# A hybrid mLSTM and state-space trunk: first head group reordered, head masks on VectorE, head output transposed amid the last unit

**Profiler page.** The page is one execution under the profiler, slowest core; times in us unless marked ns, Lnnn a source line. Parts: engine busy times, 40 slices in busy tenths (PEclk is TensorE's granted clock), DMA queues, the critical chain, the costliest instruction groups (busy, mean ns, idle before and its releaser), DMA issues.

```text
span 1603.7 us, 24707 instructions
## 1 busy us (share of the span) xinstructions
PE 1561.5 (97%) x9778; PEld 1381.9 (86%) x9778; DVE 1035.5 (65%) x1269; ACT 810.3 (51%) x1161; POOL 147.9 (9%) x150
## 2 busy tenths in 40 slices
PE   7999999999999999999999999989999999999997
PEld 6888898899989978888888888979999999788886
DVE  5545479788787545454665455888788865555446
ACT  6444484665655344444564445655656533544444
POOL 1000003133130000000000000123132100000000
PEclk9999999999999999999999999999999999999999
DMA  8655544455445556555565555435544465465551
GB/s 259 194 185 183 176 140 110 128 174 152 145 132 192 201 164 205 189 183 185 174 196 184 183 184 157 132 108 156 181 132 139 150 210 190 150 208 193 183 184 66
DMA packets 245079, 270.94 MB, mean 169 GB/s; under 512 B 12560, under 2 KB 226152, under 8 KB 245012
## 3 DMA queue, kind: packets, MB, share of 16 engines
q1 hardware_dynamic: 239504, 266.90, 52.8%
q10 hardware_dynamic: 5364, 2.98, 0.7%
q0 software_dynamic: 144, 0.15, 0.0%
HBM read 268.94 MB, written 1.05 MB: 168 GB/s over the span
## 4 chain that ended last, share of the span: by engine, by line
PE 40%; issue 31%; DVE 17%; ACT 8%; POOL 1%; DMA 1%; ACTq 0%; DVEq 0%; SPq 0%; POOLq 0%
PE bank L1409 11%; PE bank L1439 9%; PE bank L1441 9%; PE bank L1440 9%; DVE w_lo L847 6%; ACT w_hi L504 3%; DVE xcv L1066 2%; DVE zs L1117 1%; ACT R_lo L602 1%; DVE xcv L1063 1%; DVE bcv L1066 1%; PE bank L1815 1%; DVE xin L1052 1%; PE bank L1483 1%; ACT R_hi L602 1%
## 5 line engine op out<-in xcount | busy, mean ns | idle before, releaser
L847 DVE TENSOR_TENSOR w_lo<-w_raw,w_hi 128x2048 fp32r<-128x2048 f32 x248 | 577.9, 2333 | 307.0 <-ACT w_hi L504 306.9
L504 ACT ACTIVATE w_hi<-w_raw 128x2048 fp32r<-128x2048 f32 x248 | 472.9, 1912 | 186.5 <-PE bank L1441 114.2
L1409 PE MATMUL bank<-u_hi,w_hi 128*128 128x256 f32 x1152 | 329.0, 286 | 12.3 <-DVE w_lo L847 12.3
L1409 PE MATMUL bank<-u_lo,w_hi 128*128 128x256 f32 x1152 | 323.3, 281 | 0.0
L1409 PE MATMUL bank<-u_hi,w_lo 128*128 128x256 f32 x1152 | 323.3, 281 | 0.0
L1439 PE MATMUL bank<-w_hi,ha_hi 128*128 128x512 f32 x704 | 279.2, 397 | 3.1 <-DVE w_lo L847 2.1
L1441 PE MATMUL bank<-w_hi,ha_lo 128*128 128x512 f32 x704 | 275.3, 391 | 0.0
L1440 PE MATMUL bank<-w_lo,ha_hi 128*128 128x512 f32 x704 | 274.6, 390 | 0.0
L1409 PEld LDWEIGHTS bank<-u_hi,w_hi 128*128 128x128 f32 x1152 | 219.4, 190 | 17.4 <-DVE w_lo L847 8.9
L1409 PEld LDWEIGHTS bank<-u_lo,w_hi 128*128 128x128 f32 x1152 | 220.2, 191 | 1.2
L1409 PEld LDWEIGHTS bank<-u_hi,w_lo 128*128 128x128 f32 x1152 | 220.5, 191 | 0.0
(11 more groups left out here) (276 smaller groups left out, 2362.9 us busy)
## 6 DMA issues: line engine op xcount, KB each, us to landing
w_raw<-in_w_ffn_dram SPq DMA_DIRECT2D x262, 512.0 KB, 4.3
w_raw<-in_w_in_dram SPq DMA_DIRECT2D x160, 512.0 KB, 4.9
w_raw<-in_w_branch_b_dram SPq DMA_DIRECT2D x32, 512.0 KB, 4.5
w_raw<-in_w_branch_a_dram SPq DMA_DIRECT2D x16, 512.0 KB, 4.4
w_raw<-in_w_out_dram SPq DMA_DIRECT2D x16, 512.0 KB, 3.8
w_raw<-in_w_ple_gate_dram SPq DMA_DIRECT2D x16, 512.0 KB, 4.5
y_feat<-in_w_ple_dram ACTq DMA_DIRECT2D x2, 1024.0 KB, 5.0
h<-in_x_dram SPq DMA_DIRECT2D x2, 512.0 KB, 5.5
```

Source lines behind the costliest of these rows:

```text
L504: a_.activation(whi[slot][:, :, :], raw[slot][:, :, :], ACT.Copy).then_inc(sem["w_hi"], 1)
L847: v_.tensor_tensor(wlo[slot][:, :, :], raw[slot][:, :, :], whi[slot][:, :, :].bitcast(F32), ALU.subtract).then_inc(sem["w_lo"], 1)
L1409: i = mm(o, w[slot][:, k, cs], x[:, k, :], start=(k + q == 0 and not seeded), stop=(k == KD - 1 and q == 2 and not seeded), skip_group_che ...
```

**Old kernel.**

- median of 3 runs: 1605.79 us (1605.76 to 1606.98)
- the profiled execution: 1605.45 us, span 1603.7 us
- TensorE (PE) busy: 1561.5 us, 97%
- VectorE (DVE) busy: 1035.5 us, 65%
- ScalarE (ACT) busy: 810.3 us, 51%
- GpSimd (POOL) busy: 147.9 us, 9%
- mean granted TensorE clock: 0.993
- mean memory traffic: 169 GB/s

**Task.**

```python
u = rmsnorm(h, g_mix[i])
proj = u @ w_in[i]
q, k, v, o_pre, i_pre, f_pre, z, xbc, dt_raw, gate_pre = split(proj)
ha = mlstm_chunkwise(q, k, v, i_pre + b_igate, f_pre + b_fgate)     # 4 heads, q and k 128 wide, v 256 wide
ha = rmsnorm(ha, g_mlstm_head) * sigmoid(o_pre)
xs, bm, cm = split(silu(causal_dwconv(xbc, conv_w, conv_b)))
dt = softplus(dt_raw + dt_bias)                                     # 32 heads in 4 groups of 8
yb = ssd_chunked(xs, dt, -exp(a_log), bm, cm)
#   decay = exp(masked differences of cumulative dt*a), per head
#   y = (cb * decay) @ (x * dt) + (cc @ state) * exp(acs)
yb = rmsnorm((yb + xs * d_skip) * silu(z), g_ssm_out)
g_a, g_b = split(sigmoid(gate_pre))
h = h + (g_a * (ha @ w_branch_a) + g_b * (yb @ w_branch_b)) @ w_out
```

**Patch.** In the first group, the softplus of the gates comes before `step(1)`, its small matmuls stand at the middle of their unit rather than at three quarters, `M4` is written by ScalarE (four rows instead of 128), and the mask products go from GpSimd to VectorE. `step(9)`, which is `step(0)` of the next group, comes before the closing steps in the first group; in later groups it stands where it was. In later groups TensorE transposes the head output at three quarters of unit GA instead of before it, and ScalarE copies the values before its last convolution tanh. In all groups but the last, ScalarE writes `R_lo` of the next group before `ha_hi`.

```diff
@@ GpSimd
-                pool.wait_ge(sem["cbm_done"], G + 1)
-                for c in range(NC):
...
+                if not first:
+                    pool.wait_ge(sem["cbm_done"], G + 1)
+                    for c in range(NC):
...
@@ ScalarE
                     if first:
+                        step(0)
                         act.wait_ge(sem["rms_ready"], lay * 4 + 2)
...
                         values()
+                        row_scale(lay, 1)
                         act.wait_ge(sem["row_bcast"], 1)
                         a_.activation(e_a[:, :], row_all[:, lay, 40:72], ACT.Exp).then_inc(sem["ea_ready"], 1)
-                        step(0)
-                        row_scale(lay, 1)
-                        step(1)
                         act.wait_ge(sem["x_abs"], lay + 1)
                         a_.activation(sp_b[:, :, :], sp_a[:, :, :], ACT.Exp, scale=-1.0).then_inc(sem["sp_exp"], 1)
+                        step(1)
                         step(2)
...
                         decay(0)
+                        act.wait_ge(sem["rm_ready"], lay + 1)
+                        for e in range(MH):
+                            i = a_.activation(M4[:, e, :], r_m[:, :], ACT.Copy, scale=ident[0:MH, e:e + 1])
+                        i.then_inc(sem["m4_ready"], 1)
...
                     else:
-                        step(0)
                         step(1)
...
                         decay_from_start()
+                        values()
                         tanh_conv(2, xcv[:, 2:4, :])
                         transposed_copies()
-                        values()
                         step(5)
...
+                    if first:
+                        step(9)
                     if not last:
...
                             part_of(R_hi, dA_hi, g + 1, 0, half)
+                        act.wait_ge(sem["y_done"], G + 1)
+                        for half in range(2):
+                            part_of(R_lo, dA_lo, g + 1, 0, half).then_inc(sem["r_built"], 1)
                     act.wait_ge(sem["ha32_ready"], G + 1)
...
+                    if not first:
+                        step(9)
@@ VectorE
+                    def heads_weighed():
+                        for c in range(NC):
+                            dve.wait_ge(sem["exp_done"], G * 4 + (2 * c + 2))
+                            v_.tensor_tensor(seg[:, c, :, :], seg[:, c, :, :],
+                                             cbm[:, c, :].unsqueeze(1).broadcast_to([P, EH, P]), ALU.mult)\
+                                .then_inc(sem["m_ready"], 1)
+                        dve.wait_ge(sem["acs_exp"], G * 2 + 2)
+                        v_.tensor_tensor(cs[:, :, :], cs[:, :, :], bcv[:, 1, P:2 * P].unsqueeze(1).broadcast_to([P, EH, P]),
+                                         ALU.mult).then_inc(sem["cs_ready"], 1)
+
                     if first:
...
+                        softplus_gates(lay)
                         step(1)
-                        softplus_gates(lay)
                         step(2)
...
                         weighted_inputs()
+                        heads_weighed()
                         gate_half(0)
...
                     step(8)
+                    if first:
+                        step(9)
...
                     evac(GA, gate_a[:, bass.ds(g * 2, 2), :])
+                    if not first:
+                        step(9)
@@ TensorE
-                        unit(BC, lambda *a: feat(*a, between=lambda: small_back(lay)))
+                        unit(BC, lambda *a: feat(*a, between=lambda: small_back(lay), place=0))
                         unit(QK, feat)
-                        unit(X01, lambda *a: feat(*a, between=lambda: gates(lay)))
+                        unit(X01, lambda *a: feat(*a, between=lambda: gates(lay), place=0))
...
                         outputs(1).then_inc(sem["y_done"], 1)
+                        heads_back()
                     else:
...
                         outputs(1).then_inc(sem["y_done"], 1)
-                    pe.wait_ge(sem["hn_ready"], G + 1)
-                    for t in range(2):
-                        for c in range(NC):
-                            i = nc.tensor.transpose(bank[3][:, t * S + c * P:t * S + (c + 1) * P],
-                                                    num[:, c, t * P:(t + 1) * P], ident[:, :])
-                    i.then_inc(sem["hnT_done"], 1)
-                    if not first:
-                        unit(GA, feat)
+                        unit(GA, lambda *a: feat(*a, between=heads_back))
```

More of the change, by code:

```diff
@@ L140, in trunk @@
         squares_at = top[0]
-        M4 = sb("M4", [P, MH, S])
+        M4 = sb("M4", [MH, MH, S])
         squares, _ = at("squares", [P, 2, D // 2], F32, squares_at)
@@ L261, in trunk @@
             gtk_ready w_raw0 w_raw1 w_raw2 w_hi w_lo w_hi_half w_lo_half unit_done const_ready in_loaded0 in_loaded1 gains_loaded gains_tr par_taken w_first w_hi_first w_lo_first par_loaded
-            wsm_loaded p_loaded out_stored rows_done m4_clear par_tr h_ready sq_ready var_ready rms_ready
+            wsm_loaded p_loaded out_stored rows_done rm_ready m4_ready par_tr h_ready sq_ready var_ready rms_ready
              u_hi_ready u_lo_ready silu_done prod_done h1_hi_ready h1_ready small_done x_abs sp_exp
@@ L430, in row_norm, with group @@
                 power(n + 1, "var_ready", var[:, :], "rms_ready", rms[:, :])
-            def group(lay, g):
+            def group(lay, g, first):
                 G = pool.snap(lay * NG + g)
@@ L453, in group @@
                                  ALU.mult).then_inc(sem["pm_ready"], 1)
-                pool.wait_ge(sem["cbm_done"], G + 1)
-                for c in range(NC):
[L457 to L463, removed]
+                if not first:
+                    pool.wait_ge(sem["cbm_done"], G + 1)
+                    for c in range(NC):
+                        pool.wait_ge(sem["exp_done"], G * 4 + (2 * c + 2))
+                        g_.tensor_tensor(seg[:, c, :, :], seg[:, c, :, :],
+                                         cbm[:, c, :].unsqueeze(1).broadcast_to([P, EH, P]), ALU.mult)\
+                            .then_inc(sem["m_ready"], 1)
+                    pool.wait_ge(sem["acs_exp"], G * 2 + 2)
+                    g_.tensor_tensor(cs[:, :, :], cs[:, :, :], bcv[:, 1, P:2 * P].unsqueeze(1).broadcast_to([P, EH, P]),
+                                     ALU.mult).then_inc(sem["cs_ready"], 1)
                 power(G + 1, "hvar_ready", hvar[:, :], "hrms_ready", hrms[:, :])
@@ L470, in _ @@
                 row_norm(lay * 4 + 1)
-                g_.memset(M4[:, :, :], 0.0).then_inc(sem["m4_clear"], 1)
-                with nc.gpsimd.Fori(0, NG) as g:
-                    group(lay, g)
+                group(lay, 0, True)
+                with nc.gpsimd.Fori(1, NG) as g:
+                    group(lay, g, False)
                 power(lay + 1, "yvar_ready", var[:, :], "yrms_ready", rms[:, :])
@@ L737, in body @@
                     a_.activation(zs[:, :, :], y_feat[:, bass.ds(g * 4, 4), :], ACT.Square).then_inc(sem["ysq_ready"], 1)
[L738 to L741, removed]
                     scaled(GA)
@@ L773, in _ @@
                 for q in range(4):
-                    shi(lay, K_GB + q + 2)
+                    if q:
+                        shi(lay, K_GB + q + 2)
                     for t in range(4 * q, 4 * q + 4):
@@ L1017, in gate_rows @@
                 ch.wait()
-                ch.add(v_.tensor_tensor_scan(r_m[:, P:], r_w[:, P:], r_w[:, P:], m_start[:, :], ALU.max, ALU.max))
-                ch.wait()
+                v_.tensor_tensor_scan(r_m[:, P:], r_w[:, P:], r_w[:, P:], m_start[:, :], ALU.max, ALU.max)\
+                    .then_inc(sem["rm_ready"], 1)
+                dve.wait_ge(sem["rm_ready"], lay + 1)
                 ch.add(v_.tensor_copy(r_x[:, 0:2, :], r_w[:, :].rearrange("p (c t) -> p c t", c=NC)))
@@ L1025, in gate_rows @@
                 ch.add(v_.tensor_scalar(r_x[:, 4, :], r_m[:, P:], m_start[:, :], -1.0, ALU.subtract, ALU.mult))
[L1026 to L1030, removed]
+                v_.tensor_scalar(r_x[:, 5, :], r_w[:, 0:P], r_m[:, P - 1:P], None, ALU.subtract)\
+                    .then_inc(sem["row_ready"], 1)
             def groups(lay):
@@ L1306, in _ @@
                         .then_inc(sem["evac"], 1)
-                    slo(lay, K_GB + q + 2)
+                    if q:
+                        slo(lay, K_GB + q + 2)
                     dve.wait_ge(sem["yb_hi_ready"], lay * 4 + q + 1)
@@ L1396, in zero_bank, with feat @@
                    stop=False, skip_group_check=True)
-            def feat(slot, b, xh, xl, seeded=False, between=None, ready=None):
+            def feat(slot, b, xh, xl, seeded=False, between=None, ready=None, place=KD // 2):
                 for m in range(2):
@@ L1403, in feat @@
                     for k in range(KD):
-                        if between and m == 1 and k == KD // 2:
```

(11 more changed lines are left out.)

**Estimate beforehand.** TensorE, 97% busy, was taken to bound the kernel; 8 us from the first group and group one plus 8 us from the later groups made 16 us, so 1590 us, with 1582 to 1600 us in 8 of 10 cases.

**After the run.** Change in run time: -0.28%.

| | before | after |
|---|---|---|
| median | 1606.15 us (16 runs) | 1601.83 us (16 runs) |
| range | 1604.76 to 1607.87 us | 1599.71 to 1604.14 us |
| ratio | | 0.9972, 95% interval 0.9965 to 0.9979 |
| profiled execution, its span | 1605.45, 1603.7 us | 1601.34, 1599.6 us |
| mean granted clock of the runs, mean time lost to it | 0.9943, 9.1 us (the 20 runs of before that stand beside four of the experiments) | 0.9926, 11.9 us (16 runs) |

The change made the kernel 4.3 us faster, where 16 us were forecast. The last line is the mean of (1 - mean clock of a run) times its span: the full-speed time that TensorE lost while it was granted less than full clock. Some 3 to 4 us of it in the profiled executions (3.7 before, 3.2 after) lie behind the last matmul, where TensorE has nothing left to do and they cost nothing; so only differences between kernels count.

A forecast was written before the change was run, and what follows sets the result against it.

The forecast's parts named there:

- the first of these terms: First group and group one: two weight waits and their clock loss removed, up to 9 us per layer, 4 kept.
- a new wait of about 4 us for the head output: First group, head transposes: TensorE arrives sooner and waits about 4 us, with its clock loss.
- one fall, about 1.5 us: First group, behind the new head output wait: a clock loss; such a fall costs 1.5 us each time.
- this bound: Group one: after the first group's gains it is bound by keys and distances on the other engines; no size given.
- Softplus sooner and the `M4` copies on ScalarE: First group: these two changes about cancel out.
- The term for the later groups: Later groups: transposes amid GA hide nearly all of 7.5 us, earlier values 1.5 of 2.2 us: 8 us.

The follow-up runs named there:

- the first group's part alone: The changed kernel with head transposes before GA, values after the transposed copies and R_lo after ha_hi again: 1610.18 us against 1607.18 us, ratio 1.0022.
- the later groups' part alone: The kernel before plus head transposes amid GA, values before the last convolution tanh, R_lo before ha_hi (also in the first group): 1597.48 us against 1606.38 us.

**Why the prediction was wrong.**

The kernel took 1601.83 us against 1606.15 us, 4.3 us less, where 16 us less were forecast: 8 us from the reordered first group of each layer and 8 us from the later groups.

The step that failed is the first of these terms. The forecast took the two waits for a split weight unit (one in the first group, one in group one, the group after it) and the fall of the clock behind each as up to 9 us per layer, charged a new wait of about 4 us for the head output with its clock loss against them, and kept 4 us per layer. With the first group's part alone the kernel took 1610.2 us against 1607.2 us, so the term is a loss of 3 us and not a gain of 8 us. This is the main cause of the shortfall. What was mis-sized is what came back. In the traces of the kernels before and after, from the start of a layer's mixer to the from-start sums of group one (the matmuls of `R_hi` and `R_lo` with a matrix of ones):

- Waits. The two waits with a small third one beside them, 6.1 us in layer 1 and 6.2 us in layer 2, are gone. In their place stand 0.7 us for `M4`, 2.1 us for the head output, 0.8 and 0.7 us for `R_lo` and 1.3 us for the keys: 5.6 us in each layer, where 4 us had been charged.
- Clock. Before, 1.7 us of full-speed time were lost behind each of the two waits, 3.4 us per layer. After, it was 3.4 us in layer 1 and 5.1 us in layer 2, where the forecast charged one fall, about 1.5 us. It put that fall at the head transposes, whose wait of 2.1 us was followed by none, and put nothing in group one, where the clock was at half for 7 us.
- The sum. Up to the from-start sums of group one layer 1 gained nothing and layer 2 lost 1.8 us, against 4 us of gain forecast for each.

Three experiments bear on this.

- The early X01 split of group one brings nothing. With this split put back to the end of the first group the scores of group one in layer 1 still started at 295.6 us, since they wait for the keys on VectorE. The time of 1600.6 us can't be told from the changed kernel's. The forecast named this bound, and then counted what TensorE had won on its way to it as kept.
- The half clock behind the three short waits costs something. From the scores to the from-start sums group one took 9.1 us before and 12.7 us after, in both layers. With TensorE kept busy in the waits by matmuls that nobody reads, the scores started at the same time, the clock stayed at 1.00 and the same stretch took 9.6 us. But of some 6 us less lost to the clock about 2 us were seen in the time: that kernel ran at 0.9958 of the kernel before, against 0.9972 for the change, and the two intervals overlap by 0.0006.
- With the mask products of the first group put back on GpSimd the kernel was about 2 us slower than the changed one, so this step is probably not where the loss lies. The split for unit O did go from 4.44 to 2.28 us with the products off GpSimd, and each product took 1.2 us on VectorE, as forecast. The Trainium skill says in "GPSIMD Engine Reference", section 1, that GpSimd shares its SBUF interfaces with VectorE and contends with VectorE instructions that read two SBUF inputs; the split is such a one, and the trace agrees, with 4.43 us beside GpSimd's products and 2.28 us without.

Softplus sooner and the `M4` copies on ScalarE were said to cancel out; they do not quite. The from-start sums of the first group start 1.1 us later than before in layer 1, 0.7 us of it a wait for `M4`. In layer 2 the stretch ahead of them, from the first group's scores, took 8.7 us instead of 6.1 us, because the clock was at half for about 3 us in it. That fall came also with the wait for `M4` filled by matmuls that nobody reads, so the wait is not shown to be its cause. `M4` back on VectorE was not run.

The term for the later groups was near in size, and partly by luck. The forecast took 8 us from transposing the head output amid GA and copying the values sooner. With the later groups' part alone the kernel took 1597.5 us against 1606.4 us, 8.9 us less, and in the changed kernel the waits for head output and values of the later groups (7.5 and 2.2 us) are gone. But with that part alone about half of the gain in its trace was there before the first of these transposes: `R_lo` written earlier cut the wait for the X01 split from 2.5 to 0.7 us in each layer, which the forecast had not priced and had counted for the first group's part. Behind group one's from-start sums the changed kernel gained 2.9 us per layer, 5.8 us in all, in part because TensorE now waits up to 1.6 us for `ysum` at the end of each layer's groups.

Over all runs the changed kernel loses 11.9 us to the clock and the later groups' part alone 6.8 us, which is 5.1 us less; their times differ by 4.3 us. In the two profiled executions TensorE's recorded waits are 0.8 us less in the changed kernel, the loss to the clock within the groups is 3.4 us more and the span 2.6 us longer. So beside the later groups' part the first group's part saved next to nothing in waits and paid in the clock. That removing the clock's falls would give back the whole is not shown: the filled waits gave back about 2 us. In the kernel with the first group's part alone the clock is as before (9.0 against 9.3 us lost), its profiled execution has 2.7 us more in waits, and about 5 us of it are in neither. Why is left open, and so is why the same waits are followed by a fall in one execution and not in another.

The range was too narrow for a term that rests on what TensorE finds after it has been made faster in one place.

**What to carry to other kernels.**

A wait of the busiest engine is worth only the distance to the next thing that it will wait for: find in the trace when the next inputs (here the keys at 295 us) are ready, and count no more than that. On TensorE, compare the granted clock too: three short waits close together were followed by twice the time at half clock that one long wait had been, and the mean clock of many runs shows it where one trace may not. Where a change has parts that act in different places, time each part alone: the better half here, by itself, beat the whole by 4.3 us.

**What the runs showed of the hardware.**

After waits of 0.8, 0.7 and 1.3 us within 5 us, none of them longer than the 2.1 us wait at the head transposes that was followed by no fall, TensorE ran 7 us at 0.50 of its clock; with 23 filler matmuls in the three waits it stayed at 1.00. The length of a wait alone does not decide it. With the X01 split put back to the end of the first group, the same wait of 1.84 us stands in both layers of one execution: in layer 1 the clock stayed at 1.00 behind it, and in layer 2 it was 0.69 and 0.50 in the next two slices of 2 us.

Identical executions differ in this: with the scores of the later groups moved into unit X23 the kernel had a mean clock of 0.993 to 0.998 over ten runs, and the run with 0.998 was the fastest, at 1600.5 us against a median of 1604.5 us. The Trainium skill, in "TensorE: Matmul & The Clock Gate", Part 1, says that the number of matmuls that the same kernel runs at the lower clock at its start varies from run to run; here the falls in the middle of a kernel vary from run to run too.
